# Running sums of a selective scan: out of the product array, into a DMA that lands beside the mask

## The chip, the cores and the metric

The kernel runs on all 8 cores of one Trainium2 chip. The time is the device time of the slowest core in microseconds (us). The cores don't exchange data: each takes one half (32 tiles of 128 frames) of one of the four sequences and runs the same program.

## The reference

One layer over x (4 x 8192 x 1024) with 16 learned tokens ahead: `h = h + W_out [retention || SSD]`, then `h = h + W2 relu(W1 norm(h))^2`, then a last norm. Both mixers read one projection of `norm(h)`. The change is in the SSD mixer (16 heads, 4 groups, state 128, chunks of 64 in the reference; the kernel scans in tiles of 128, which is the same sum), cut here to what matters:

```
dt   = softplus(dt_raw + dt_bias) * valid
a_cs = cumsum(dt * a)                               # the running sums, per head
lmat = exp(where(causal, a_cs[l] - a_cs[s], -inf))  # 128 x 128 per head and tile
cb   = C . B                                        # per group
y_diag = (cb * lmat) @ (x dt)
states = B^T @ (x dt exp(a_cs[-1] - a_cs));  h = exp(a_cs[-1]) h + states
y_off  = (C . h_prev) * exp(a_cs)
```

So for each full tile the kernel needs, for each of 16 heads, a 128 x 128 matrix that has `a_cs[l]` along its free axis on every partition; the value per partition (`-a_cs[s]` plus the log of dt) goes in as the bias of the exponential. Entries with l < s must come out as 0.

## The kernel before

A core works in four stages, each in an order written out by hand for each engine (`pe`, `act`, `dve`, `pool`, `sp`), with semaphores between them.

1. **Retention** (0 to about 800 us): 33 short tiles (NP, only k and v, since they only feed the state), then 32 full ones (NF; about 15.8 us each). In a full tile TensorE does `rproj` for q, k, v, g, and between them `scores`, `attend`, `outer` of the tile before. SP's queue turns q and k by DMA (`qT`, `kT`, L415 and L417), and turns the normed rows two tiles ahead (L370). GpSimd (POOL) adds the halves of the rotation (`add`, L574), and issues the loads of the next stage's weights: `issue_to`, two of 256 KB (written) a tile in the first twelve full tiles (L544).
2. **SSD over the short tiles**: `sproj`, `conv` and states of the 33 short tiles in pairs u = 0 to 17; beside it `f_step` works out the running sums of all full tiles at once (`piece` on TensorE, `take_piece` on DVE) and, up to now, cuts them into three bf16 parts (`splits`) that one DMA turns into `aT`.
3. **SSD scan over the 32 full tiles** (1097 to about 1840 us; about 23.7 us a tile, index j). TensorE's order in a tile (L1138 on): select 0 and 1, cb, sproj, outp(j-2, 0), select 2 and 3, outp(j-2, 1), ydiag 0, yoff 0, ydiag 1, yoff 1, sproj, conv, fstates, two more sproj and conv, zproj 0, conv, zproj 1. `select(j, g)` (L1011) is 4 products of a 64-row choosing matrix `sel` with the 64 rows of `aT`: it sums the three parts of a head's running sums and the mask (-30000 where l < s in steps of 8) into one PSUM bank, for 4 heads. ACT's `spread(j, g)` (L1396) takes the exponential of each head from that bank into `LT`; then DVE's `mask` (L1804, C.B times the triangle) and `mt` (L1811: `min` with BIG, times the masked C.B) make the left operand of ydiag. ACT's order: spread 0, 1, take (L1354), y_norm(j-1, 0) (L1418), spread 2, 3, y_norm(j-1, 1), then takes and silus (L1378) of the next pair, y_sq(j) (L1407) and the gate silus (L1386). DVE's: mask, mt 0, mt 1, residual, mt 2, mt 3, weigh_x (L1797), residual (L1819), y_off (L1826), y_add (L1834), y_off, y_add, tap of the conv, state (L1840). conv(u+1, b0) (L954) uses the PSUM bank that the second y_off has to leave. POOL's: one cast of w_ff1 or w_ff2 (j < 16; L548, L551), decay (L632), four halos (L625), gate 0 and 1 (L640), rs4 (L646, L648).
4. **Feed-forward**, from about 1865 us, with both matrices in bf16 (`w1_scr`, `w2_scr` in DRAM, written by those casts) loaded at the end of stage 3 (`load_w1` L659, `load_w2` L663), paced by TensorE.

## Time and profile before

| | |
|---|---|
| three runs | 2779.97, 2780.92, 2944.32 us; median 2780.92 |
| profiled execution | 2780.45 us; span of its slowest core 2778.9 us |
| spans of the 8 cores | 2767.1 to 2778.9 us, mean granted clock 0.990 to 0.994 |
| busy in the span | PE 2684.7 us (97%), weight loads 1803.8 (65%), DVE 1223.1 (44%), ACT 1342.2 (48%), POOL 986.4 (35%) |
| chain that ended last | PE 90%, DMA 3%, DVE 2%, issue 2%; L1011 has 1.2% |
| DMA | 293.95 MB, mean 106 GB/s |

The span runs from the first to the last instruction of a core; the execution's own time is 1.55 us longer. The busy time of PE is modelled (matmuls overlap), so two matmuls that follow each other closely count as no gap; a gap shows more safely in the weight loads (PEld). Line numbers are those of the kernel before.

### The profile page before, as it was taken

How to read it: one execution, taken by the hardware profiler on the slowest of the kernel's cores; microseconds unless marked ns; L12 is line 12 of the kernel's file. 1: busy time of each engine (PE TensorE's matmuls, PEld its weight loads, DVE VectorE, ACT ScalarE, POOL GpSimd, SP SyncE). 2: the span in 40 equal slices, each digit the busy share in tenths (PEclk: the TensorE clock that was granted, in tenths of full speed). 3: DMA queues.
4: the chain of work that ended last, by engine and by line, in shares of the span. 5: the costliest groups of instructions: out<-in, count | busy, mean ns of one | idle time of the engine just before them, and what ended most of it. 6: DMA issues, size and time to landing. Idle time of an engine off the chain costs nothing.

```text
span 2778.9 us, 66313 instructions; the slowest of 8 cores (2767.1 to 2778.9 us)
## 1 busy us (share of the span) xinstructions
PE 2684.7 (97%) x23448; PEld 1803.8 (65%) x23668; DVE 1223.1 (44%) x2280; ACT 1342.2 (48%) x3062; POOL 986.4 (35%) x1358
## 2 busy tenths in 40 slices
PE   6999999999989999999999999979999999999998
PEld 3445455555568887666666666656767676767775
DVE  3335677777665556555555555531111111111111
ACT  4555544444445555777777777742323232322221
POOL 4444555555532111222222222243434333333332
PEclk9999999999999999999999999989999999999999
DMA  9997787454536535565764343473111111111111
GB/s 189 179 181 159 147 164 145 124 128 123 120 77 114 105 77 123 106 144 132 153 134 107 88 107 88 107 232 110 44 51 47 51 47 51 47 51 47 51 47 35
DMA packets 412354, 293.95 MB, mean 106 GB/s; under 512 B 343680, under 2 KB 352128, under 8 KB 411520
## 3 DMA queue, kind: packets, MB, share of 16 engines
q1 hardware_dynamic: 395552, 237.23, 35.5%
q0 software_dynamic: 16480, 52.47, 10.0%
q8 instruction: 198, 3.24, 0.5%
q14 instruction: 124, 1.02, 0.1%
HBM read 183.10 MB, written 75.76 MB: 93 GB/s over the span
## 4 chain that ended last, share of the span: by engine, by line
PE 90%; DMA 3%; DVE 2%; issue 2%; ACT 1%; POOL 1%; SPq 0%; DVEq 0%; POOLq 0%; ACTq 0%
PE ps L765 21%; PE ps L1214 16%; PE ps L1195 16%; PE ps L929 14%; PE ps L1047 8%; PE ps L954 5%; PE ps L966 4%; DMA arena<-w_scr 1%; PE ps L1011 1%; PE ps L786 1%; DMA arena<-arena 1%; PE ps L841 0%; PE ps L1082 0%; PE ps L1079 0%; PE ps L824 0%
## 5 line engine op out<-in xcount | busy, mean ns | idle before, releaser
L765 PE MATMUL ps<-arena 128*128 128x512 bf16 x2947 | 662.8, 379 | 10.9 <-DVE arena L1547 4.5
L765 PEld LDWEIGHTS ps<-arena 128*128 128x128 bf16 x3040 | 292.0, 98 | 342.1 <-issue 8.1
L1195 PE MATMUL ps<-arena 128*128 128x128 bf16 x8192 | 465.5, 220 | 11.1 <-DMA arena<-w_scr 10.6
L1195 PEld LDWEIGHTS ps<-arena 128*128 128x128 bf16 x8192 | 462.6, 98 | 18.8 <-issue 11.4
L735 POOL TENSOR_TENSOR arena<-arena 128x512 bf16<-128x512 bf16 x256 | 278.9, 1089 | 542.7 <-ACT arena L1496 542.7
L929 PE MATMUL ps<-arena 128*128 128x256 bf16 (+1 forms) x3712 | 443.6, 274 | 3.1 <-DMA arena<-hnT_scr 2.9
L1496 ACT ACTIVATE arena<-ps 128x512 bf16<-128x512 f32 x256 | 151.8, 594 | 604.0 <-PE ps L1195 521.6
L1214 PE MATMUL ps<-arena 128*128 128x512 bf16 x1985 | 438.9, 379 | 4.3 <-DMA arena<-w_scr 1.0
L929 PEld LDWEIGHTS ps<-arena 128*128 128x128 bf16 x3712 | 361.9, 99 | 47.3 <-issue 4.0
L1214 PEld LDWEIGHTS ps<-arena 128*128 128x128 bf16 x2048 | 199.0, 98 | 235.5 <-issue 1.4
L1782 DVE SCALAR_TENSOR_TENSOR ps<-arena,ps 128x256 f32<-128x256 bf16 (+1 forms) x464 | 202.4, 482 | 234.2 <-PE ps L954 233.4
L1378 ACT ACTIVATE arena<-ps,arena 128x256 bf16<-128x256 f32 (+1 forms) x464 | 193.0, 467 | 184.8 <-DVE ps L1782 184.6
L574 POOL TENSOR_TENSOR arena<-arena 128x512 bf16<-128x512 f32 x194 | 246.9, 1276 | 86.1 <-DVE arena L1547 82.7
L1047 PE MATMUL ps<-arena 128*128 128x512 bf16 x992 | 227.0, 382 | 2.7 <-DVE arena L1863 0.9
L1257 ACT ACTIVATE arena<-ps,arena 128x128 bf16<-128x128 f32 x520 | 149.0, 375 | 155.4 <-PE ps L765 142.3
L1546 DVE TENSOR_TENSOR arena<-ps,arena 128x512 f32<-128x512 f32 x194 | 133.5, 688 | 184.3 <-PE ps L765 143.4
L954 PE MATMUL ps<-arena 128*128 128x256 bf16 (+1 forms) x1392 | 189.7, 272 | 10.9 <-ACT arena L1354 4.9
L1354 ACT ACTIVATE arena<-ps 128x512 bf16<-128x512 f32 (+1 forms) x232 | 138.7, 598 | 106.9 <-PE ps L929 101.5
L640 POOL TENSOR_TENSOR arena<-arena 128x512 f32<-128x512 f32 x64 | 74.0, 1157 | 323.4 <-DVE arena L1834 323.4
L1940 DVE SCALAR_TENSOR_TENSOR arena<-arena 128x1024 f32<-128x1024 f32 x32 | 59.9, 1873 | 287.6 <-POOL arena L727 287.6
L1047 PEld LDWEIGHTS ps<-arena 128*128 128x128 bf16 x1024 | 98.2, 98 | 112.5 <-issue 3.9
L954 PEld LDWEIGHTS ps<-arena 128*128 128x128 bf16 x1392 | 132.4, 98 | 42.6 <-issue 19.7
(164 smaller groups left out, 2872.8 us busy)
## 6 DMA issues: line engine op xcount, KB each, us to landing
arena<-xin SPq DMA_DIRECT2D x97, 512.0 KB, 4.7
hnT_scr<-arena SPq DMA_DIRECT2D x65, 256.0 KB, 3.7
arena<-hnT_scr SPq DMA_DIRECT2D x65, 256.0 KB, 3.7
w_scr<-w_ff POOLq DMA_DIRECT2D x16, 1024.0 KB, 8.5
hmid_scr<-arena SPq DMA_DIRECT2D x32, 512.0 KB, 2.7
arena<-hmid_scr SPq DMA_DIRECT2D x32, 512.0 KB, 3.6
out<-arena SPq DMA_DIRECT2D x32, 512.0 KB, 2.9
arena<-w_in POOLq DMA_DIRECT2D x56, 256.0 KB, 6.2
```

The costliest lines, as they stand in the source:

```text
L574: e.tensor_tensor(out=dst, in0=tA[c % 2], in1=tB[c % 2], op=ALU.add).then_inc(S["r_add"], 1)
L735: e.tensor_tensor(out=flat(uT[(U + j) % 2][:, 4 * g:4 * g + 4, :]), in0=relu[n % 2], in1=relu[n % 2], op=ALU.mult).then_inc(S["c_u"], 1)
L765: m = e.matmul(bank(pbank(c)), lhsT=hnT[i % 3][:, kc, :], rhs=wR[:, kc, c0:c0 + 512], start=(kc == 0), stop=(kc == 7))
L929: m = e.matmul(o, lhsT=wx[:, kc, c0:c0 + T], rhs=rhs, start=(kc == 0), stop=(kc == 7), skip_group_check=True)
L954: m = e.matmul(bank(VBANK[n])[:, k * 256 + off:k * 256 + 256], lhsT=diag[:, blk * 3 + w, :], rhs=xcb[:, blk, w + off:w + 256], start=(w == ...
L1047: m = e.matmul(bank((4, 7)[h]), lhsT=lhs, rhs=wO[:, kc, h * 512:(h + 1) * 512], start=(kc == 0), stop=(kc == 15))
L1195: m = e.matmul(bank((0, 1, 6)[n % 3])[:, k * T:(k + 1) * T], lhsT=w1g[g][:, kc, k * T:(k + 1) * T], rhs=h2T[j % 2][:, kc, :], start=(kc == ...
L1214: m = e.matmul(bank((3, 5)[h]), lhsT=uT[(U + j) % 2][:, fc, :], rhs=w2f[fc][:, h * 512:(h + 1) * 512], start=(fc == 0), stop=(fc == 31))
L1257: m = e.activation(out=v[i % 2][:, hd * DK:(hd + 1) * DK], in_=bank(pbank(c))[:, k * T:(k + 1) * T], func=AF.Copy, scale=sc)
L1378: e.activation(out=o, in_=src, func=AF.Silu, bias=C("cb")[:, blk:blk + 1]).then_inc(S["s_silu"], 1)
L1496: e.activation(out=relu[n % 2], in_=bank((0, 1, 6)[n % 3]), func=AF.Relu).then_inc(S["c_relu"], 1)
L1782: m = e.scalar_tensor_tensor(out=o, in0=xcb[:, blk, 3 + off:259], scalar=C("cw")[:, blk * 4 + 3:blk * 4 + 4], in1=o, op0=ALU.mult, op1=ALU ...
```

## The change

Three parts.

- **The running sums are spread by DMA in f32.** `piece` has one more product for each of the four pieces of 8 full tiles, with the operands exchanged, so that the running sums come out turned (rows are tile and head, 128 of them). DVE copies them to `aTs`, SP writes them to a DRAM scratch `aT_scr` and waits for that. Then for each tile SP issues four DMAs that put 4 heads' sums (2 KB) onto all 128 partitions, 256 KB each, into `ab[g]`. For tile j+1 they go out within tile j, each after the spread that last read its buffer. GpSimd's new `keep(j+1)` adds -1e30 where l < s: four passes over 128 x 512 f32, between the gates of tile j and rs4(j). `spread` then reads `ab[g]` from SBUF and waits for `keep`.
- **What falls away**: `select` and its operands (512 products of 128 columns), the splits on DVE, their turn and the loads of `sel`, the triangle in `mask` (now a copy) and the `min` in `mt`.
- **The casts of w_ff1 and w_ff2** (16 DMAs from DRAM to DRAM, 1 MB written each) are issued by POOL in full tiles 13 to 28 of the retention, one each, instead of in the first 16 tiles of the scan.

In the scan SP's order within a tile changes: the load of the next pair's rows and the four new DMAs stand ahead of `load_yr`, `turn_ys`, `store_h`, `load_res`.

```diff
@@ host_constants: cstb
-    cstb = np.concatenate([np.eye(T), U, I8], axis=1)
+    cstb = np.concatenate([np.eye(T), (U - 1.0) * 1e30], axis=1)
@@ buffers
-    aT = at(166144, [NF // 2, T], BF16)
+    ab = [at(176384, [4, T], F32), at(180480, [4, T], F32), at(166144, [4, T], F32), at(168192, [4, T], F32)]
-    sel = [at(176384, [8, T], BF16), at(180480, [8, T], BF16)]
+    aTs = at(98400, [4, T], F32)
@@ sp
-            def load_sums():
-                e.wait_ge(S["r_yst"], 16 * NF)
-                e.wait_ge(S["r_PT"], 2 * NF)
-                for h in range(2):
-                    e.dma_start(out=flat(sel[h]), in_=sel_d[:, h * 8 * T:(h + 1) * 8 * T]).then_inc(S["sel"], 16)
-                e.wait_ge(S["b_v"], BV["splits"])
-                e.dma_start_transpose(out=aT, in_=flat(splits)).then_inc(S["b_aT"], 16)
+            def load_sums(j):
+                if j == 0:
+                    e.wait_ge(S["r_yst"], 16 * NF)
+                    e.wait_ge(S["r_PT"], 2 * NF)
+                    e.wait_ge(S["r_Sbf"], NF)
+                    e.wait_ge(S["b_aT"], NPF)
+                    for k in range(NPF):
+                        c0, c1 = PIECES_F[k]
+                        e.dma_start(out=aT_d[c0 * 16:c1 * 16, :], in_=aTs[0:(c1 - c0) * 16, k, :]).then_inc(S["b_aTd"], 16)
+                    e.wait_ge(S["b_aTd"], 16 * NPF)
+                for g in range(4):
+                    if j > 0:
+                        e.wait_ge(S["s_LT"], 4 * (j - 1) + g + 1)
+                    src = aT_d[j * 16 + 4 * g:j * 16 + 4 * g + 4, :].rearrange("h t -> (h t)").unsqueeze(0).to_broadcast([T, 4 * T])
+                    e.dma_start(out=flat(ab[g]), in_=src).then_inc(S["s_ab"], 16)
@@ sp, scan
+                if t == 1 and u + 2 < U:
+                    load_pair(u + 2)
+                if j < NF - 1:
+                    load_sums(j + 1)
                 load_yr(j)
...
-                if t == 1 and u + 2 < U:
-                    load_pair(u + 2)
@@ pool
                 elif i < N:
-                    issue_to(min(40, 16 + 2 * (i - NP + 1)))
+                    t = i - NP + 1
+                    issue_to(16 + 2 * t if t <= 12 else min(56, 40 + t - 12))
+            def keep(j):
+                e.wait_ge(S["s_ab"], 64 * (j + 1))
+                for g in range(4):
+                    e.tensor_tensor(out=ab[g], in0=ab[g], in1=later.unsqueeze(1).to_broadcast([T, 4, T]), op=ALU.add).then_inc(S["s_am"], 1)
@@ pool, scan (keep(0) stands ahead of the loop)
                 for h in range(2):
                     gate(j, h)
                 if j < NF - 1:
+                    keep(j + 1)
                     rs4(j)
@@ pe, piece
+                    e.matmul(bank(7)[0:w, 0:T], lhsT=src[:, c0 * 16:c1 * 16], rhs=C("U"), start=True, stop=True, skip_group_check=True)
@@ pe, yoff: the waits of select(j, 1) now stand here; scan
-                select(j, 0)
-                select(j, 1)
                 cb(j)
...
-                select(j, 2)
-                select(j, 3)
@@ act, spread
-                e.wait_ge(S["s_sel"], 4 * j + g + 1)
+                e.wait_ge(S["s_am"], 4 * j + g + 1)
...
-                    m = e.activation(out=LT[:, h, :], in_=bank(5 + g % 2)[:, k * T:(k + 1) * T], func=AF.Exp,
+                    m = e.activation(out=LT[:, h, :], in_=ab[g][:, k, :], func=AF.Exp,
                                      bias=nb[:, j * 16 + h:j * 16 + h + 1])
@@ dve: the eight passes of splits are gone from f_step; take_piece is followed by
+                    e.tensor_copy(out=aTs[0:w, k - 2, :], in_=bank(7)[0:w, 0:T]).then_inc(S["b_aT"], 1)
@@ dve, mask and mt
-                e.tensor_tensor(out=cbm, in0=bank(3).rearrange("p (g n) -> p g n", g=4), in1=tri.unsqueeze(1).to_broadcast([T, 4, T]),
-                                op=ALU.mult).then_inc(S["s_mask"], 1)
+                e.tensor_copy(out=cbm, in_=bank(3).rearrange("p (g n) -> p g n", g=4)).then_inc(S["s_mask"], 1)
-                e.scalar_tensor_tensor(out=lt, in0=lt, scalar=BIG, in1=cbm[:, g, :].unsqueeze(1).to_broadcast([T, 4, T]),
-                                       op0=ALU.min, op1=ALU.mult).then_inc(S["s_MT"], 1)
+                e.tensor_tensor(out=lt, in0=lt, in1=cbm[:, g, :].unsqueeze(1).to_broadcast([T, 4, T]), op=ALU.mult).then_inc(S["s_MT"], 1)
```

## Rows read from the trace of the kernel before

**Rows 1.** Windows: stretch, length, busy us (instructions) by engine, clock, DMA share, GB/s

```profile
1120.00:1476.00 356.00, 348.35 (x2772) 236.91 (x2800) 205.20 (x343) 257.71 (x678) 101.02 (x167) 0.99 0.63 138
1476.00:1808.00 332.00, 328.38 (x2607) 222.34 (x2634) 192.65 (x322) 239.70 (x631) 85.63 (x142) 1.00 0.40 97
```

**Rows 2.** Line L551, the casts of w_ff2, POOL: ns min/median/max, first to last start

```profile
L551 POOL DMA_DIRECT2D w_scr<-w_ff x8: 607/616/625, 1285.5 to 1451.6; - x8
```

**Rows 3.** Waits, 1142 to 1800 us: engine, line, releaser, total us, times, longest

```profile
POOL arena L646 <- ACT arena L1407: 177.5, 27, 6.9
...
ACT arena L1396 <- PE ps L1011: 29.3, 28, 1.4
PEld ps L1011 <- issue: 23.7, 56, 0.4
PEld ps L954 <- issue: 11.0, 28, 0.7
```

**Rows 4.** Timeline, one full tile of the scan: start, us, engine, line, operation, count, idle before

```profile
1517.09 0.84 ACT L1378 ACTIVATE arena<-ps,arena 128x256 bf16<-128x256 f32 x2 [0.99 <-DVE ps L1782]
...
1522.45 0.45 PEld L1011 LDWEIGHTS ps<-arena 64*128 64x128 bf16 x8 [0.42 <-issue]
...
1523.05 0.24 PEld L1024 LDWEIGHTS ps<-arena 128*128 128x128 bf16 x4
...
1524.59 2.18 ACT L1396 ACTIVATE arena<-ps,arena 128x128 bf16<-128x128 f32 x8
...
1527.08 0.96 ACT L1418 ACTIVATE arena<-arena 128x256 bf16<-128x256 f32 x2
...
1529.20 2.18 ACT L1396 ACTIVATE arena<-ps,arena 128x128 bf16<-128x128 f32 x8 [1.16 <-PE ps L1011]
...
1531.55 0.69 DVE L1811 SCALAR_TENSOR_TENSOR arena<-arena 128x512 bf16<-128x512 bf16 x1 [0.34 <-ACT arena L1396]
...
1535.28 0.68 DVE L1826 TENSOR_TENSOR arena<-ps,arena 128x512 f32<-128x512 f32 x1
...
1536.08 0.57 PEld L954 LDWEIGHTS ps<-arena 128*128 128x128 bf16 x6 [0.38 <-issue]
```

**Rows 5.** Groups by form, ACT, whole span: count, busy us, mean ns, idle before

```profile
L1396 ACT ACTIVATE arena<-ps,arena 128x128 bf16<-128x128 f32 x512 | 139.4, 384 | 33.3 <-PE ps L1011 32.9
...
L1378 ACT ACTIVATE arena<-ps,arena 128x256 bf16<-128x256 f32 x452 | 189.2, 470 | 177.7 <-DVE ps L1782 177.5
...
L1418 ACT ACTIVATE arena<-arena 128x256 bf16<-128x256 f32 x128 | 61.0, 558 | 1.8 <-POOL arena L648 1.8
```

**Rows 6.** Line L850, running-sum products, PE: ns min/median/max

```profile
L850 PE MATMUL ps<-arena x18: 179/275/275, 345.5 to 894.9; 128*128 128x128 f32 x16, 128*128 128x16 f32 x2
```

**Rows 7.** Groups by form, POOL, whole span

```profile
L640 POOL TENSOR_TENSOR arena<-arena 128x512 f32<-128x512 f32 x64 | 74.0, 1157 | 323.4 <-DVE arena L1834 323.4
```

**Rows 8.** DMA issues: KB each, median us from issue to landing

```profile
arena<-sel SPq DMA_DIRECT2D x2, 256.0 KB, 4.2
```

**Rows 9.** Timeline, one full tile of the retention: turn of k, then scores

```profile
615.66 1.23 SPq L417 DMA_TRANSPOSE arena<-arena  x1
...
624.23 0.65 PEld L811 LDWEIGHTS ps<-arena 128*128 128x128 bf16 x8
```

**Rows 10.** Line L417, turn of k, 493 to 749 us, no loads beside it

```profile
DMA to landing us min/median/max: 3.1/3.2/3.6
```

**Rows 11.** Line L417, turn of k, 340 to 429 us, beside the loads of w_in

```profile
DMA to landing us min/median/max: 5.6/6.5/8.7
```

**Rows 12.** Line L446, turn of the retention's rows, 1120 to 1452 us, casts beside it

```profile
DMA to landing us min/median/max: 4.1/7.6/10.0
```

**Rows 13.** Line L446, 1476 to 1785 us, no casts beside it

```profile
DMA to landing us min/median/max: 3.3/4.1/5.7
```

**Rows 14.** Timeline of POOL at the end of the scan

```profile
1827.05 0.20 POOL L646 TENSOR_SCALAR arena<-arena 128x4 f32<-128x4 f32 x1 [2.74 <-ACT arena L1407]
```

**Rows 15.** Chain of waits, 1840 to 1870 us

```profile
1842.69 22.24 DMA arena<-w_scr
```

More of the change, by code:

```diff
@@ L24 @@
 D_FF = 4096
-BIG = 3.0e38
 def _cst_layout(NP):
@@ L35, in _cst_layout @@
     return lay, off
-CSTB_N = 128 + 128 + 16
+CSTB_N = 128 + 128
 def host_constants(NP):
@@ L59, in host_constants @@
     U = (np.arange(T)[:, None] <= np.arange(T)[None, :]).astype(np.float32)
-    sel = np.zeros((T, 16, T))
-    for k in range(T):
-        if k % 64 < 48:
-            sel[k, k % 16, :] = 1.0
-        else:
-            sel[k, :, :] = np.where(k % 64 - 48 < np.arange(T) // 8, -30000.0, 0.0)[None, :]
-    I8 = (np.arange(T)[:, None] // 8 == np.arange(16)[None, :]).astype(np.float32)
-    cstb = np.concatenate([np.eye(T), U, I8], axis=1)
-    return dict(U=U, kd=kd, vs=vs.reshape(T, -1), G=G, G2=G * G / DK, sdec=[float(v) for v in sdec], sel=sel.reshape(T, -1).astype(ml_dtypes.bfloat16),
+    cstb = np.concatenate([np.eye(T), (U - 1.0) * 1e30], axis=1)
+    return dict(U=U, kd=kd, vs=vs.reshape(T, -1), G=G, G2=G * G / DK, sdec=[float(v) for v in sdec],
                 cstb=cstb.astype(ml_dtypes.bfloat16), DT=DT.reshape(T, -1).astype(ml_dtypes.bfloat16))
 SEM_NAMES = (
-    "cst", "cstb", "dtt", "sel", "wk0", "wk1", "wk2", "wk3", "wk4", "wk5", "wk6", "wk7", "wdt", "wv0", "wv1", "wv2", "wv3", "wv4", "wv5", "wv6", "wv7", "wqg", "wS", "wO", "w1b", "w2b",
+    "cst", "cstb", "dtt", "wk0", "wk1", "wk2", "wk3", "wk4", "wk5", "wk6", "wk7", "wdt", "wv0", "wv1", "wv2", "wv3", "wv4", "wv5", "wv6", "wv7", "wqg", "wS", "wO", "w1b", "w2b",
     "k_sc", "v_sc", "qg_sc", "S_sc", "O_sc", "w1_0", "w1_1", "w1_2", "w1_3", "w1_4", "w1_5", "w1_6", "w1_7",
@@ L230, in build_program @@
     ident = cstb[:, 0:128]
-    tri = cstb[:, 128:256]
-    I8 = cstb[:, 256:272]
+    later = cstb[:, 128:256]
     nw = C("nw")
@@ L331, in build_program @@
         ["p_neg", "p_abs", "p_sp", "p_dt", "p_da", "p_shift", "p_zero"] + [f"p_sum{d}" for d in LEVELS] + ["p_tot", "p_rel", "p_w"] +
-        ["f_neg", "f_abs", "f_sp", "f_max", "f_da", "f_rel", "f_nb", "f_w", "f_pad", "f_hi", "f_r1", "f_mid", "f_r2", "splits"])}
-    BV["end"] = BV["splits"]
+        ["f_neg", "f_abs", "f_sp", "f_max", "f_da", "f_rel", "f_nb", "f_w"])}
+    BV["end"] = BV["f_w"]
     BA = {n: k + 1 for k, n in enumerate(["p_e", "p_l", "p_x", "f_e", "f_l", "f_ln", "f_ea", "f_ed", "f_x"])}
@@ L680, in pool @@
                         load_wO(u)
+            keep(0)
             for j in range(NF):
@@ L990, in pstates @@
                 states(i, 1, 4)
-            def select(j, g):
-                if j == 0 and g == 0:
-                    e.wait_ge(S["b_aT"], 16)
-                    e.wait_ge(S["sel"], 32)
-                if g == 0 and j > 0:
-                    e.wait_ge(S["s_H"], 2 * j + 2)
-                if g == 0 and j == 0:
-                    e.wait_ge(S["r_y"], NF)
-                if g == 1:
-                    if j > 0:
-                        e.wait_ge(S["s_ym"], 2 * j)
-                        e.wait_ge(S["s_silu"], 2 * min(ZB[j] - 3, NB0[U]))
-                    else:
-                        e.wait_ge(S["s_silu"], 2 * NB0[UP + 1])
-                if g >= 2:
-                    e.wait_ge(S["s_LT"], 4 * j + g - 1)
-                r = slice(64 * (j % 2), 64 * (j % 2) + 64)
-                for k in range(4):
-                    h = 4 * g + k
-                    m = e.matmul(bank(5 + g % 2)[:, k * T:(k + 1) * T], lhsT=sel[h // 8][r, h % 8, :], rhs=aT[r, j // 2, :],
-                                 start=True, stop=True, skip_group_check=True)
-                m.then_inc(S["s_sel"], 1)
             def cb(j):
@@ L1089, in yoff @@
                     e.wait_ge(S["s_Hbf"], j + 1)
-                e.wait_ge(S["s_LT"], 4 * j + 3 + h)
+                    if j == 0:
+                        e.wait_ge(S["r_y"], NF)
+                elif j > 0:
+                    e.wait_ge(S["s_ym"], 2 * j)
+                    e.wait_ge(S["s_silu"], 2 * min(ZB[j] - 3, NB0[U]))
+                else:
+                    e.wait_ge(S["s_silu"], 2 * NB0[UP + 1])
                 for k in range(2):
```

33 lines of the change are left out of this document (15 added, 18 removed).

## The prediction

> **What bounds the kernel now.** I read the windows first. In the two halves of the scan PE is busy 348.35 of 356 us and 328.38 of 332, and with 0.63 or 0.40 of the DMA engines busy alike [rows 1]. So the casts, which stand in the first half, cost the scan nothing, and taking them out there gains nothing. A tile takes (1451.6 - 1285.5) / 7 = 23.73 us, by the casts that POOL issues once a tile [rows 2]. But a busy PE hides short waits, so I went on to the waits [rows 3] and to one tile in order of time [rows 4]. ACT waits 29.3 us in 28 tiles for the second pair of select, 1.05 us a tile; PE's weight loads stand 0.42 us ahead of each select; and 28 times, about 0.39 us each, ahead of L954, the conv. The tile shows why: conv's weight load starts at 1536.08, behind y_off on DVE, which ends at 1535.28 + 0.68 = 1535.96 [rows 4]. So each tile has two paths that meet at this conv: PE's own instructions (ready 0.38 us early), and the one that holds it up, from the gate silu over the table load, 16 exponentials, mt, weigh_x, residual, y_off on DVE. On the second one PE's share is only ACT's wait for select.
>
> **Taking select out, PE's path.** From the end of the weight loads ahead of it (1522.45 - 0.42 = 1522.03) to cb's first (1523.05) there are 1.02 us [rows 4]; about 0.2 of that is the streaming gap that stays. So a pair of selects costs some 0.8 us, 1.6 us a tile, and in 28 tiles 45 us. That is the gain if PE alone set the pace, and below 2%.
>
> **The same on the path that binds.** Without select the second eight exponentials start as soon as y_norm lets them: its second instruction starts 0.96 - 0.558 = 0.40 us after its first [rows 4, 5], the next could start 0.40 later, at 1527.88. In that tile ACT waited 1.16 us by the row but 1529.20 - 1527.88 = 1.32 by these starts; for the mean tile I take 1.05 + 0.16 = 1.21 us. That is the whole gain where nothing else changes.
>
> It does change: the exponentials now read f32 from SBUF instead of PSUM. No row shows an exponential of 128 columns from SBUF. Today eight take 2.18 us, so they start (2.18 - 0.384) / 7 = 0.257 us apart [rows 4, 5]. One bound is no difference. The other is the whole difference in duration at 256 columns, y_norm from SBUF at 558 ns against silu from PSUM at 470: +0.088 us each [rows 5]. The nearest rows are the starts of such pairs: 0.96 - 0.558 = 0.40 us from SBUF, 0.84 - 0.470 = 0.37 from PSUM [rows 4, 5], +0.03 us. I take +0.03 for 15 starts and +0.09 once, for the last one's end: 0.54 us. A tile gains 1.21 - 0.54 = 0.67 us; 28 tiles 18.8 us. With no difference it is 1.21 x 28 = 34 us, with +0.088 it is (1.21 - 16 x 0.088) x 28 = -5.5 us, a loss. PE's path, 1.6 us shorter, comes about 1.3 us early at the conv and then waits.
>
> The Trainium skill speaks against this part of the change (VectorE: DVE Perf Modes, the section on the TRN2 errata): an instruction of ScalarE with its source in SBUF has a fixed cost of 224 cycles against 172 from PSUM, at 1.2 GHz. That would be 43 ns each, an estimate from that page, 0.69 us a tile, and a gain of 14.5 us in 28 tiles instead of 18.8. By the 88 ns of duration the trace agrees in sign; by the 30 ns between starts it is a little milder.
>
> **What does not lie on that path.** mask becomes a copy from the same 512 columns of PSUM: at most the 0.68 us that such a DVE pass takes now [rows 4], behind ACT's table load and first exponentials, so nothing; had that cover gone, it would be the same 0.68. mt without `min` still reads LT and f32 C.B: the same 0.69 us [rows 4]. In the first two tiles outp is missing, select comes in time for ACT, and they only get dearer: 2 x 16 x 0.03 = 1 us. The eight DVE passes of splits lie beside TensorE's stage 2: nothing. Four more f32 products like L850 (0.275 us [rows 6]) on PE: +1 us.
>
> **keep on POOL.** Four passes over 128 x 512, f32 with bf16, like the gate: 4 x 1.157 = 4.6 us a tile [rows 7]. They stand behind gate 1 and ahead of rs4, decay and the halos. There POOL waits 177.5 us in 27 tiles for y_sq, 6.6 us each [rows 3], so keep fits with 2 us to spare. Uncovered, what passes 6.6 us would delay rs4, y_norm, and then halo and take. It must be ready at the next table load's end, over 10 us after gate 1.
>
> **The four DMAs.** 256 KB each. The load of sel, as large, lands in 4.2 us [rows 8]; four in a row, each behind a spread, the last issued after the second eight exponentials. From there to the next tile's first one there are 23.7 - (1531.38 - 1524.59) = 16.9 us; less 4.6 for keep leaves 12 us for landing. SP waits in the meantime; behind it stand load_yr (wanted two tiles on), turn_ys (now about 2 us later, wanted at the next outp), store_h, load_res, and the turn of x and B late in the tile. None is short of time. The next pair's load moves ahead, to the tile's start. Cost nothing; a landing over 12 us costs its excess in each of 31 tiles.
>
> **The casts in the retention.** POOL issues one in 0.616 us [rows 2], and only r_ry stands behind it, which waits for DVE's sum anyway. The question is the turn of k: SP issues it at 615.66, scores load it at 624.23, so it may take 8.5 us [rows 9]. Alone it lands in 3.2 us [rows 10]; beside two loads of w_in, issued at the same moment, in 6.5, at most 8.7 [rows 11]. A cast moves twice as much. Beside casts the turn of the retention's rows lands in 7.6 (at most 10.0) instead of 4.1 [rows 12, 13]; only every other one meets a cast, so I take 5.1 to 5.9 us for meeting one. k then lands in 8.3 to 9.1 us: 0 to 0.6 us late, 16 times; near the lower end, 2 us in all.
>
> **The end of the scan.** There POOL waits only 2.74 us ahead of rs4 [rows 14], so keep delays rs4 and the weight loads behind it by 4.6 - 2.7 = 1.9 us. Feed-forward waits for such a load (22.24 us in the chain [rows 15]). The waits of the last two tiles for select go, which could give it back or not: bounds -2 to +6, I take +2.
>
> **Sum.** -18.8 + 1 + 1 + 2 + 2 = -12.8 us. From the profiled execution's 2780.45 (0.5 below the median of 2780.92, so the same thing) that is 2767.6 us, -0.5%.
>
> **Rivals.**
> 1. *The read from SBUF costs nothing.* The wait of 1.21 us goes in full: 34 - 1 - 2 - 2 = 29 us gained, 2751 us. For it: within one instruction ACT streams alike from both. Against: 88 and 30 ns in the rows. Chance 0.17.
> 2. *The read costs its full 88 ns.* +5.5 in 28 tiles, +2.8 in the first two, +5 for the rest: 2794 us, slower than before. It decides from 1.21 / 16 = 0.076 us an instruction on; only y_norm's duration speaks for it, its starts against. Chance 0.11.
> 3. *The cast makes k late.* Place: the wait of scores. Every us beyond 8.5 costs 16 us. At the 8.7 of [rows 11] plus another 3.3 (a cast is double the loads of w_in) it is 12.0: 3.5 x 16 = 56 us, and 2780.45 - 14.8 + 56 = 2822 us. At 9.5 it is 2782, no gain left. Against: a turn beside a cast has taken at most 10.0. Chance 0.12, mostly near the lower figure.
> 4. *The spread DMAs land late*, over 12 us after issue, since 128 partitions read the same 2 KB, or SP is held up. At 14 us: 2 x 31 = 62 us, 2830; at 15, 2861. Nothing in the rows is near. Chance 0.06.
>
> The forecast itself has 0.50, with 2759 to 2777 as its own range; 0.04 is left for waits that I don't see.
>
> **Numbers.** Range 2748 to 2800: rival 1 and 2 inside, half of rival 3; what is left out is the upper half of 3, rival 4 and a bit on each side, under 0.2. About 2% (56 us) is what a measurement of this kernel can tell from no change. Faster by that would need more than select's whole 45 us on PE: 0.03. Slower by it (2836 and above): rival 4 and the tail of 3, 0.06. Within: 0.91.
>
> **What would show it.** In the changed profile: a tile of 23.0 to 23.1 us; the wait of L1396 for select gone, eight exponentials in about 2.4 us instead of 2.18; the gap ahead of the conv grown from 0.39 to 1.3 us or so; keep at 1.16 us a pass, in POOL's old wait for y_sq; the turn of k in tiles 13 to 28 landing in 8 to 9 us and PE barely waiting at scores; the spread DMAs landing in 4 to 7 us. Wrong would prove: the gap at the conv not growing while the tile shrinks by 1.2 us or more (rival 1, or PE's path had bound), ACT waiting for keep (rival 4, or keep slower than the gate), retention tiles 13 to 28 longer than 15.8 us (rival 3).

## The result, and the profile after

The changed kernel takes 2855.05 us by the median of its four runs (2817.87, 2817.88, 2892.21, 3046.19); the kernel before, in the same series, 2780.44 us (2779.93 to 2944.32). The comparison leaves out the runs in which the chip itself ran slower; what is left gives a ratio of 1.0135, 95% interval 1.0106 to 1.0165. So the change costs about 37 us, which is clear of zero and below 2%. The prediction said 2767.6 us, in a range of 2748 to 2800: the sign was wrong and the time lies outside the range.

| | before | after |
|---|---|---|
| profiled execution | 2780.45 us | 2817.87 us |
| span of the slowest core | 2778.9 | 2816.3 (core 2) |
| spans of the 8 cores | 2767.1 to 2778.9 | 2788.3 to 2816.3 |
| mean granted clock of the cores | 0.990 to 0.994 | 0.984 to 0.990 |
| PE busy in the span | 2684.7 us | 2661.8 us |

The stages can be cut out of every core's trace by the first and last matmul of a line: scores for the retention's full tiles, C.B for the scan.

| us, core 2 (all cores) | before | after |
|---|---|---|
| retention, first to last scores | 495.6 (495.1 to 497.0) | 554.6 (528.5 to 554.6) |
| from there to the first C.B | 303.5 (303.0 to 307.9) | 304.5 (303.6 to 304.7) |
| scan, first to last C.B | 726.3 (726.3 to 728.1) | 707.4 (705.0 to 707.4) |
| from there to the end | 953.9 (940.9 to 953.9) | 949.6 (948.0 to 957.9) |

The scan gained 18.9 us on core 2. The retention lost 59.0 there (59.2 by the moment at which it ends). The whole loss stands where only the casts were changed.

Two windows of core 2 after, the retention's tiles with a cast and the scan; columns as in [rows 1]:

```profile
500.00:760.00 260.00, 220.14 (x1326) 111.05 (x1352) 156.94 (x378) 97.02 (x208) 114.36 (x144) 0.93 0.79 153
1200.00:1840.00 640.00, 616.16 (x4718) 418.63 (x4772) 392.42 (x636) 489.71 (x1257) 293.83 (x388) 1.00 0.57 143
```

The first of these windows before:

```profile
500.00:760.00 260.00, 258.26 (x1691) 136.04 (x1723) 194.19 (x472) 122.83 (x263) 135.63 (x165) 1.00 0.49 122
```

In 260 us PE went from 258.26 busy to 220.14, its granted clock from 1.00 to 0.93, and the DMA engines' share from 0.49 to 0.79. The waits of the retention after, with those of PE (engine, line, releaser, total us, times, longest), name the place:

```profile
PE ps L819 <- DMA arena<-arena: 41.2, 16, 6.6
```

L819 is scores, and the transfer is the turn of k, now L406 (L417 before). Its own rows from 485 to 790 us, 16 tiles, are these: ns that SP needs to issue it, then landing. [Rows 10] is its answer before.

```profile
L406 SPq DMA_TRANSPOSE arena<-arena x16: 1231/1232/2570, 490.2 to 783.9; - x16
...
DMA to landing us min/median/max: 9.1/11.0/15.3
```

Before, it landed in 3.1 to 3.6 us. One tile in order of time shows how (start, us, engine, line, idle before):

```profile
681.46 1.23 SPq L404 DMA_TRANSPOSE arena<-arena  x1
...
683.30 0.61 POOL L550 DMA_DIRECT2D w_scr<-w_ff  x1
683.44 2.57 SPq L406 DMA_TRANSPOSE arena<-arena  x1
...
686.26 10.49 SPq L359 DMA_TRANSPOSE arena<-arena  x1
...
698.96 1.01 PE L819 MATMUL ps<-arena 128*128 128x128 bf16 x8 [6.58 <-DMA arena<-arena]
```

POOL issues the cast at 683.30 and SP the turn of k at 683.44, so the two are in flight together. SP then needs 10.49 us to issue the next turn, that of the hidden rows (L359); over the 16 tiles it needs 6.4 to 10.5 us. The same turn's row after, and one of it before (L370 there), undisturbed:

```profile
L359 SPq DMA_TRANSPOSE arena<-arena x16: 6395/8005/10489, 491.7 to 785.4; - x16
```

```profile
617.15 1.23 SPq L370 DMA_TRANSPOSE arena<-arena  x1
```

The chain that ended last has this turn of k as one piece:

```profile
683.44 15.28 DMA arena<-arena
```

The eight products of scores behind that wait take 1.01 us where eight took 0.61 before, and the window around them has half the clock, the 1.2 GHz level:

```profile
698.00:700.00 2.00, 1.01 (x8) 0.99 (x10) 0.28 (x1) 0.00 (x0) 0.00 (x0) 0.50 1.31 347
700.00:705.00 5.00, 4.81 (x30) 2.52 (x30) 2.79 (x5) 0.07 (x1) 0.78 (x1) 0.83 0.32 118
```

So the 59.0 us of the retention on this core are 41.2 of waiting and a rest of 17.8, 1.1 us a tile, for which the lowered clock is the one thing the rows show. The other cores wait 24.1 (core 5) to 36.5 us (core 3) in as many places.

In the scan after (core 2, 1200 to 1840 us) the by-form groups of ACT and POOL, which answer to [rows 5, 7], and the waits, which answer to [rows 3], are:

```profile
L1390 ACT ACTIVATE arena<-arena 128x128 bf16<-128x128 f32 x448 | 136.6, 388 | 0.3
...
L1412 ACT ACTIVATE arena<-arena 128x256 bf16<-128x256 f32 x112 | 50.1, 495 | 0.0
```

```profile
L646 POOL TENSOR_TENSOR arena<-arena 128x512 f32<-128x512 f32 x109 | 127.4, 1200 | 0.0
L640 POOL TENSOR_TENSOR arena<-arena 128x512 f32<-128x512 f32 x54 | 62.4, 1156 | 278.3 <-DVE arena L1821 278.3
```

```profile
POOL arena L652 <- ACT arena L1401: 56.6, 28, 4.2
...
PEld ps L968 <- issue: 18.6, 27, 1.4
...
PEld ps L1015 <- issue: 15.3, 14, 1.3
PE ps L968 <- DVE arena L1813: 12.0, 14, 1.1
PE ps L1015 <- ACT arena L1372: 8.8, 14, 0.8
```

The exponentials (L1390) wait for nothing any more, neither for a product nor for GpSimd's mask (L646). GpSimd still has 56.6 / 28 = 2.0 us a tile to spare ahead of rs4. PE's weight loads now stand idle in two places, ahead of the conv (L968) and in every other tile ahead of C.B (L1015): (18.6 + 15.3) / 28 = 1.21 us a tile. From its line's first and last start, L654, once a tile, has a tile at (1828.4 - 1205.2) / 27 = 23.08 us:

```profile
L654 POOL TENSOR_TENSOR arena<-arena x28: 1018/1019/1020, 1205.2 to 1828.4; 128x4 f32<-128x4 f32 x28
```

### The profile page after: what moved, and what is told of

It reads as the page before. It is cut to its first block, busy times and chain, and to the rows that moved or that the text cites. A ratio compares the mean times of both kernels' runs of the same rounds, so it can differ in the third digit from the quotient of the medians.

```text
span 2816.3 us, 65558 instructions; the slowest of 8 cores (2788.3 to 2816.3 us)
## 1 busy us (share of the span) xinstructions
PE 2661.8 (95%) x22944; PEld 1780.6 (63%) x23164; DVE 1236.7 (44%) x2278; ACT 1355.1 (48%) x3062; POOL 1128.9 (40%) x1486
## 3 DMA queue, kind: packets, MB, share of 16 engines
q0 software_dynamic: 16480, 52.47, 10.5%
## 4 chain that ended last, share of the span: by engine, by line
PE 77%; DMA 10%; ACT 4%; DVE 4%; issue 3%; POOL 2%; SPq 0%; DVEq 0%; ACTq 0%; POOLq 0%
PE ps L773 16%; PE ps L1208 15%; PE ps L1189 15%; PE ps L943 12%; DMA arena<-arena 7%; PE ps L1038 7%; PE ps L968 5%; PE ps L980 2%; ACT arena L1372 1%; ACT arena L1401 1%; POOL arena L573 1%; DMA hmid_scr<-arena 1%; DVE arena L1813 1%; PE ps L819 1%; DVE arena L1541 1%
## 5 line engine op out<-in xcount | busy, mean ns | idle before, releaser
L773 PE MATMUL ps<-arena 128*128 128x512 bf16 x2947 | 677.9, 385 | 10.1 <-DVE arena L1541 2.9
L1208 PE MATMUL ps<-arena 128*128 128x512 bf16 x1985 | 438.9, 379 | 4.2 <-DMA arena<-w_scr 0.9
L1038 PE MATMUL ps<-arena 128*128 128x512 bf16 x992 | 226.9, 382 | 5.6 <-DVE arena L1850 3.9
L968 PE MATMUL ps<-arena 128*128 128x256 bf16 (+1 forms) x1392 | 190.4, 272 | 20.6 <-DVE arena L1813 13.0
L968 PEld LDWEIGHTS ps<-arena 128*128 128x128 bf16 x1392 | 132.7, 98 | 52.8 <-issue 29.4
```

The source lines that it names most:

```text
L773: m = e.matmul(bank(pbank(c)), lhsT=hnT[i % 3][:, kc, :], rhs=wR[:, kc, c0:c0 + 512], start=(kc == 0), stop=(kc == 7))
L968: m = e.matmul(bank(VBANK[n])[:, k * 256 + off:k * 256 + 256], lhsT=diag[:, blk * 3 + w, :], rhs=xcb[:, blk, w + off:w + 256], start=(w == ...
L1038: m = e.matmul(bank((4, 7)[h]), lhsT=lhs, rhs=wO[:, kc, h * 512:(h + 1) * 512], start=(kc == 0), stop=(kc == 15))
L1208: m = e.matmul(bank((3, 5)[h]), lhsT=uT[(U + j) % 2][:, fc, :], rhs=w2f[fc][:, h * 512:(h + 1) * 512], start=(fc == 0), stop=(fc == 31))
```

## The experiments

All of them are compared with the kernel before on their own chip and in their own series: 2782.54 us for the first four, 2783.05 for the next four, 2784.03 for the last two. A cast is whole where it writes 1 MB and half where it writes 512 KB. Two of the expectations say that in the changed kernel's code the scan's casts stood in the first 14 tiles (and one in 1.75 tiles in the run with halves); the code has them in the first 16, so one a tile, and one in two tiles. The arguments stand with these numbers. All stages are those of the table above, read from one profiled execution of each kernel.

**1. Only the running sums: the casts back where they were.**

```diff
-                    t = i - NP + 1
-                    issue_to(16 + 2 * t if t <= 12 else min(56, 40 + t - 12))
+                    issue_to(min(40, 16 + 2 * (i - NP + 1)))
```

> The changed kernel with the 16 casts of w_ff1 and w_ff2 back in the first 16 tiles of the scan; everything else stays. Theory A (the casts hold up the turn of k in the retention; the rest of the change is worth what the prediction summed): the retention ends where it ended before, some 59 us earlier than in the changed kernel, the scan keeps its gain of 19 us, so about 2817.9 - 59 = 2759 us, ratio 0.992 to before. Rival B (the scan gained only because the casts had left it, or the spread DMAs and the casts get in each other's way there): 2775 to 2785 us.

Measured: 2821.71 us, ratio 1.0131 (1.0105 to 1.0156), so both theories miss. The retention is back at 495.1 to 497.2 us on all cores, but the scan now takes 717.1 (core 2) to 769.2 us (core 5), 731.3 in the mean against 706.3 in the changed kernel. Undoing the harmful part doesn't undo the harm: beside the new loads of the running sums the same casts cost the scan 25.0 us in the mean of the cores and 62.9 on the worst; in the retention it was 46.3 and 58.9. Core 5, a stretch of two tiles (here L479 are the four loads of the sums, L424 the turn of x and B, and L1069 the first product of y's diagonal part, which here waits for that turn):

```profile
1299.88 10.67 SPq L424 DMA_TRANSPOSE arena<-arena  x2
...
1300.37 0.62 POOL L550 DMA_DIRECT2D w_scr<-w_ff  x1
...
1310.64 4.06 SPq L479 DMA_DIRECT2D arena<-aT_scr  x4
...
1314.26 0.22 PE L1069 MATMUL ps<-arena 128*128 128x128 bf16 x1 [4.12 <-DMA arena<-arena]
...
1328.95 0.61 POOL L550 DMA_DIRECT2D w_scr<-w_ff  x1
...
1332.62 7.12 SPq L479 DMA_DIRECT2D arena<-aT_scr  x4
```

It is the picture of the retention again: a cast is issued, and what SP issues beside it takes several us to issue. POOL's mask now waits for its sums as well, and PE for the turn (1110 to 1500 us):

```profile
POOL arena L645 <- DMA arena<-aT_scr: 39.0, 11, 13.8
...
PE ps L1069 <- DMA arena<-arena: 17.7, 3, 7.5
```

**2. Only the casts moved, the running sums as before.**

```diff
-                    issue_to(min(40, 16 + 2 * (i - NP + 1)))
+                    t = i - NP + 1
+                    issue_to(16 + 2 * t if t <= 12 else min(56, 40 + t - 12))
```

> The kernel before with nothing changed but the place of the 16 casts: full tiles 13 to 28 of the retention. Theory A: the retention gets 59 us longer and nothing is given back, about 2780.4 + 59 = 2840 us; PE waits at scores in 16 tiles, 41 us in all. Rival B (part of the 59 us comes from the new scan's side, its wait order on SP or the scratch): clearly less, 2800 to 2820.

Measured: 2831.1 us, ratio 1.018 (1.0135 to 1.0226), between the two theories and nearer to A. The retention takes 523.5 to 548.8 us, the scan 726.0 to 728.8 as before. In it PE waits for the turn of k as in the changed kernel (core 3, here L812 is scores):

```profile
PE ps L812 <- DMA arena<-arena: 37.2, 16, 4.5
```

The move of the casts alone makes a loss as large as the retention's in the changed kernel (536.7 us in the mean of the cores, 542.0 there), and taking them out of the old scan gives nothing, as the prediction had it from [rows 1].

**3. The cast behind GpSimd's sum for ry, later in the tile.**

```diff
                 elif i < N:
-                    t = i - NP + 1
-                    issue_to(16 + 2 * t if t <= 12 else min(56, 40 + t - 12))
+                    issue_to(min(40, 16 + 2 * (i - NP + 1)))
                 j = i - 1 - NP
                 if j >= 0:
                     r_ry(j)
+                t = i - NP + 1
+                if i < N and t > 12:
+                    issue_to(min(56, 40 + t - 12))
```

> The changed kernel, casts still in full tiles 13 to 28 of the retention, but POOL issues each one behind r_ry instead of ahead of it, some 4 us later in the tile, when the turn of k should have landed. Theory A1 (what costs is only that cast and turn of k are issued at the same moment): the turn of k lands in 3 to 4 us, PE doesn't wait at scores, about 2760 us. Rival C (the retention's DMA engines are simply too full with a cast in each tile, wherever it stands): the turn of q or of the rows is late instead, and 2790 us or more remain.

Measured: 2803.16 us, ratio 1.0059 (1.0036 to 1.0082): rival C. On core 0 the retention costs nothing (495.5 us); on core 4 it takes 503.5, and up to 543.2 on core 3. There, on core 3, scores waits only four times between 480 and 860 us, but for up to 17.8 us. One such place:

```profile
511.20 0.63 POOL L547 DMA_DIRECT2D w_scr<-w_ff  x1 [0.21 <-issue]
...
513.92 12.43 SPq L346 DMA_DIRECT2D arena<-xin  x1
...
526.44 1.62 SPq L351 DMA_DIRECT2D arena<-aux  x1
...
527.00 0.61 POOL L547 DMA_DIRECT2D w_scr<-w_ff  x1 [0.20 <-issue]
...
528.21 8.47 SPq L404 DMA_TRANSPOSE arena<-arena  x1
...
536.77 3.79 SPq L406 DMA_TRANSPOSE arena<-arena  x1
```

Now the load of x (L346) takes 12.43 us to issue; ScalarE waits for such a load only twice in these tiles. The turn of q stands behind it on SP and is issued at 528.21, beside the next cast; scores then waits 10.06 us. So the place in the tile matters, but no place is safe: with DMA shares of 0.95 between 500 and 760 us, core 0 gets through and core 3 does not:

```profile
500.00:760.00 260.00, 258.26 (x1691) 136.05 (x1722) 194.89 (x474) 122.48 (x262) 145.26 (x179) 1.00 0.95 186
```

```profile
500.00:760.00 260.00, 239.24 (x1542) 123.66 (x1540) 173.79 (x420) 110.83 (x238) 131.74 (x163) 0.96 0.95 167
```

The first is core 0, the second core 3.

**4. Half the bytes a tile.** The 16 tiles of the retention get w_ff1 alone, as 16 halves; the eight whole casts of w_ff2 go back to the scan, one in two tiles.

```diff
-                    elif k < 48:
+                    elif k < 56:
                         kc = k - 40
-                        e.dma_start(out=w1_d[kc * T:(kc + 1) * T, :], in_=w_ff1[kc * T:(kc + 1) * T, :]).then_inc(S["w1b"], 16)
+                        e.dma_start(out=w1_d[kc * 64:(kc + 1) * 64, :], in_=w_ff1[kc * 64:(kc + 1) * 64, :]).then_inc(S["w1b"], 16)
...
-                    issue_to(40 + 16 * (j + 1) // (NF // 2))
+                    issue_to(56 + 8 * (j + 1) // (NF // 2))
```

> The changed kernel with casts of half the size: in tiles 13 to 28 of the retention 16 casts of 64 rows of w_ff1 (512 KB written each) at the old point of the tile, and the 8 of w_ff2 back in the scan. Theory A with its threshold (only what passes 8.5 us from issue costs): a turn of k lands in 3 + 4 = 7 us, PE waits hardly at all, about 2760 us. Rival D (the cost goes with the bytes): half of the 59 us stays, about 2788 us.

Measured: 2768.16 us (2765.93 to 2769.83), ratio 0.9949 (0.9934 to 0.9965), 14.4 us under the kernel before in its series: nearly the 12.8 us that the prediction had given to the change as it was, and near theory A. Retention 495.5 to 500.9 us, scan 705.4 to 709.2. On core 1, the slowest, the turn of k, 500 to 760 us:

```profile
L406 SPq DMA_TRANSPOSE arena<-arena x16: 1217/1218/2251, 508.6 to 748.9; - x16
...
DMA to landing us min/median/max: 3.7/7.2/9.8
```

With 7.2 us it lands below the 8.5 of [rows 9], and only three of the 16 make PE wait, 2.8 us in all. DMA's share is 0.80 on this core (0.72 to 0.76 on the others), as high as after the change; so what it was in the changed kernel, 0.79, is the share of a stage that has been slowed down to it.

**5. The mirror: w_ff2 whole in every second tile of the retention, w_ff1 as halves in the scan, one a tile.**

```diff
-                    issue_to(16 + 2 * t if t <= 12 else min(56, 40 + t - 12))
+                    issue_to(16 + 2 * t if t <= 12 else min(48, 40 + (t - 12) // 2))
...
-                if j < NF // 2:
-                    issue_to(40 + 16 * (j + 1) // (NF // 2))
+                if j < 16:
+                    issue_to(48 + j + 1)
```

and in `issue_to` the two matrices change places, w_ff1 being cast in halves.

> The kernel after, with the placement of the run with half casts turned round: the eight casts of w_ff2, whole (1 MB written), one in every second of the retention's tiles 14 to 28; the casts of w_ff1 as 16 halves, one in each of the scan's first 16 tiles. It tells the size of one cast from the number of bytes per tile, for both stages. Theory S (size): in the retention a cast that holds the DMA engines 10 us lands the turn of k issued beside it late whatever the tile before it did, so the eight tiles with one pay what they pay in the kernel after (2.6 us a tile, and about 1 us of half clock): retention 496 + 8 x 3.6 = 525 us on the slowest core; and in the scan halves cost nothing, 706 us. Total 2760 + 29 = 2789 us. Theory R (rate): what costs is that the next cast comes before SP's queue has caught up; with one cast in two tiles both stages stay at 496 and 706 and the total is 2760 to 2770 us. The two runs so far differ here: with one whole cast each 1.75 tiles the scan stayed at 705 to 709, which speaks for R, and the retention has not been tried.

Measured: 2782.51 us in the one run that can be compared, so without an interval. Scan 705.4 to 706.5 us, retention 506.9 to 516.4. Eight casts, one in two tiles, cost 11 to 21 us, 1.4 to 2.6 each; in the changed kernel sixteen cost 33 to 59, 2.1 to 3.7 each. Theory S is right that a whole cast at this place is paid even with a free tile behind it, and too high with its 3.6 us each; R is wrong for this place. Core 1 has eight waits for eight casts. The eight turns of k that are issued beside one land in 9.5 to 12.5 us each, the turns of the tiles between in 3.2 to 3.6:

```profile
PE ps L819 <- DMA arena<-arena: 15.8, 8, 3.8
```

With the same bytes in two tiles, whole casts take the retention to 511.9 us in the mean of the cores and halves (experiment 4) to 497.0.

**6. All casts whole in the scan, spread over 26 tiles.**

```diff
-                if j < NF // 2:
-                    issue_to(40 + 16 * (j + 1) // (NF // 2))
+                if j < 26:
+                    issue_to(40 + 16 * (j + 1) // 26)
```

together with the edit of experiment 1.

> The kernel after with all 16 casts whole and back in the scan, but spread over its tiles 1 to 26 (one each 1.6 tiles) instead of over the first 14 (16 in 14 tiles, 2821.7 us). Theory R (rate): beside the running sums' 1 MB a tile the DMA engines and SP's queue need the tile between two casts to catch up; the scan then is at 706 to 712 us on all cores, the retention at 496, and the total at 2759 to 2768 us: the casts need not have moved at all, only apart. Theory S (size): each cast costs its 2 to 3 us where it stands, 16 x 2.5 = 40 us, scan 746 us, total 2800 us.

Measured: the profiled run took 2778.62 us, another of those compared 2814.23; the ratio is 1.0049 (0.9962 to 1.0137), too wide to place it against before. The scan of the profiled run is 705.6 to 721.7 us by core, 713.6 in the mean, against 731.3 with one a tile (experiment 1) and 707.0 with eight, one in two tiles (experiment 4). In that one execution the spacing takes off most of the cost, as theory R had it, and 1.6 tiles are not quite enough; the run of 2814.23 us left no trace that would show whether it holds each time. Core 7 pays in a single wait of PE, 11.8 us, and in the mask's waits for its sums:

```profile
POOL arena L645 <- DMA arena<-aT_scr: 35.3, 11, 7.4
...
PE ps L1069 <- DMA arena<-arena: 11.8, 1, 11.8
```

**7. The same bytes in the same tiles, in halves.** Each of the 16 tiles gets one half where the whole cast stood and one behind ry.

```diff
-                    issue_to(16 + 2 * t if t <= 12 else min(56, 40 + t - 12))
+                    issue_to(16 + 2 * t if t <= 12 else min(71, 39 + 2 * (t - 12)))
                 j = i - 1 - NP
                 if j >= 0:
                     r_ry(j)
+                if i < N and i - NP + 1 > 12:
+                    issue_to(40 + 2 * (i - NP + 1 - 12))
```

with w_ff1 and w_ff2 both cast in halves.

> The kernel after, its 16 casts in the same 16 tiles of the retention and with the same bytes per tile, but each as two halves (512 KB written each): one where the whole cast stood, one behind GpSimd's sum for ry, some 11 us later in the tile. It holds the bytes and the number of tiles and changes only how long the DMA engines are taken at a stretch. Theory S (size of one): a half holds them some 6 us and no turn lands late for it, so the retention is back at 495 to 501 us on all cores and the total is 2760 to 2770 us. Theory B (bytes per tile: the 16 engines were busy 0.95 of the retention's tiles in the run with the cast behind ry, with drifts of up to 18 us): the sum of a tile's transfers is what breaks it, and halves change little: retention 515 to 545 us, total 2785 to 2815 us.

Measured: 2818.57 us by the median of four runs, 2810.1 in the quickest; ratio 1.0125 (1.0086 to 1.0164). Retention 506.9 to 540.1 us, 519.6 in the mean, against 542.0 in the changed kernel. Nearer to theory B in the total. The halves take off about half of the loss in the mean of the cores (23.9 us instead of 46.3 over the old 495.7), and leave 44 us on the worst. But the run doesn't part size from bytes as it was meant to: the second half is issued 4.5 to 5.1 us behind the first (641.71 and 646.47 on core 3), not some 11 as the expectation says, and a half alone takes 6.2 us to land (experiment 4), so the two overlap. What the runs together show is that both count: at half the bytes a tile, halves instead of whole casts save 14.9 us of the retention (511.9 to 497.0), and with halves, twice the bytes cost 22.6 (497.0 to 519.6). Core 3, 500 to 760 us, and its DMA issues by name (count, KB, median us to landing):

```profile
500.00:760.00 260.00, 234.00 (x1474) 119.55 (x1472) 170.21 (x409) 104.62 (x224) 133.69 (x170) 0.95 1.08 164
```

```profile
w_scr<-w_ff POOLq DMA_DIRECT2D x28, 512.0 KB, 8.1
...
arena<-arena SPq DMA_TRANSPOSE x42, 8.6
```

A share of 1.08, more than the whole, can only come from packets that are counted as busy beside each other; the DMA engines hardly rest in these tiles, and yet they move 164 GB/s, less than the 186 with which core 0 of experiment 3 lost nothing.

**8 and 9. y_norm behind the exponentials,** in experiment 4's kernel and in the kernel before. With the first wait of ACT gone, its own order on the path came into view.

```diff
-                if j > 0:
-                    y_norm(j - 1, 0)
                 spread(j, 2)
                 spread(j, 3)
                 if j > 0:
+                    y_norm(j - 1, 0)
                     y_norm(j - 1, 1)
```

> The run with half casts (2768.2 us), and in ScalarE's order for a scan tile the two y_norm of the tile before stand behind all four exponentials of the masks instead of around the third and fourth. In that run TensorE was busy 579.8 of 600 us of the scan, and its waits are for DVE L1813 and L968's tap, behind mask products (DVE L1799) that wait 88.3 us in 91 for the exponentials. Theory P: the mask product of the last groups is on the path, and comes about 0.5 us a tile earlier without a y_norm (0.495 us) ahead of it: scan 706 to 692 us, total 2754. Theory Q: TensorE's 20 us of idle in 600 come from elsewhere (GpSimd's sums and the taps), and the scan stays at 703 to 709: total 2768 us. Worse than that, by 5 to 10 us, if the turn of the normed y, now 0.5 to 1 us later, becomes the late one.

> The kernel before (2780 us) with the same reordering on ScalarE alone. The prediction took the scan of before to be bound by TensorE's own products with nothing of ScalarE on the path, so it says 726 us for the scan and 2780 in all, within 3. If ScalarE's order is on the path of the scan (theory P), the scan falls by 0.3 to 0.5 us a tile, 8 to 14 us, to 2766 to 2772 us. Together with the other run it tells whether the reordering is worth more with the sums' products gone than with them there.

The second of these gives the prediction otherwise than it stands: it had ACT's exponentials on the path that binds, held up by ACT's wait for select, and TensorE's own path 0.38 us ahead. A y_norm that moves out from ahead of that wait leaves the wait longer and gains nothing, which is what came.

Measured for the kernel with halves: 2754.77 us (2754.27 to 2759.51), ratio 0.9903 (0.9888 to 0.9919), with the scan at 693.0 to 694.5 us: theory P within 2 us. In the kernel before the same edit gives 2781.02 us, ratio 0.9992 (0.9976 to 1.0008), scan 724.4 to 726.9. The windows of the scan say why (1200 to 1780 us, first before with this edit on core 5, then the kernel with halves and this edit on core 0):

```profile
1200.00:1780.00 580.00, 576.14 (x4600) 387.44 (x4597) 337.45 (x562) 418.69 (x1103) 152.57 (x257) 1.00 0.56 117
```

```profile
1200.00:1780.00 580.00, 571.37 (x4417) 387.31 (x4415) 365.12 (x593) 447.83 (x1147) 277.13 (x362) 1.00 0.67 159
```

Before, PE is busy 0.993 of the scan, and what ACT's order could give goes into a longer wait for select: L1396 waits 46.3 us in 25 on core 5 with the edit, 25.2 in 24 on core 0 without it. Without select PE had 24 us of idle in 640 (core 2 after), and the reordering takes the scan from 707.0 to 693.6 us in the mean of the cores.

**10. Halves for w_ff2 as well, on top of experiment 8.**

```diff
-                if j < NF // 2:
-                    issue_to(40 + 16 * (j + 1) // (NF // 2))
+                if j < 16:
+                    issue_to(56 + j + 1)
```

> The best kernel so far (halves of w_ff1 in the retention, whole casts of w_ff2 in the scan, the two y_norm behind the exponentials: 2754.8 us), with the casts of w_ff2 as halves too, one in each of the scan's first 16 tiles. In that kernel the whole casts cost at most 0.9 us of the scan (693.0 to 694.5 us on its cores), so theory S says 2751 to 2756 us, no difference beyond the runs' own spread; if whole casts were costing hidden waits of SP's queue that TensorE does not show, 2748 us.

Measured: 2759.12 us, ratio 0.9912 (0.9897 to 0.9927), scan 692.9 to 694.7 us: no difference in the scan, as theory S had it. The total is 4 us over that of experiment 8, outside theory S's 2751 to 2756; on the slowest core it stands mostly behind the scan (959.0 us there, at most 955.2 in experiment 8), where the cores scatter. The best kernel stays that of experiment 8, about 28 us under the one before.

## Why the prediction was wrong

**The casts in the retention, the step that failed.** It put the turn of k at 8.3 to 9.1 us and the cost at 2 us. It was 11.0 us in the middle and 15.3 at most, and the cost 33 to 59 us by core. Experiment 2 shows that the casts' new place alone makes this loss. Three readings went into it:

- The slowdown was taken from another stage. Turn by turn on core 2, the seven turns of [rows 12] that met a cast had been issued within 1 us of it and landed in 9.1 to 10.0 us, the other seven in 4.1 to 6.1; so 5.1 to 5.9 us for meeting one was read rightly, for the scan. In the retention, with the cast issued 0.14 us ahead, it was 11.0 - 3.2 = 7.8. The row from the retention itself was named and not used: beside two loads of w_in, issued at the same moment, a turn lands in 6.5 us, at most 8.7 [rows 11], 3.3 and 5.5 over the 3.2 of [rows 10]. "A cast moves twice as much": that gives 9.8 in the middle and 14.2 at most, within 1.2 us of what was measured. The 3.3 us were used once, in rival 3, which the step then gave 0.12.
- The price per microsecond of waiting was right: (11.0 - 8.5) x 16 = 40 us, and PE waits 41.2. But nothing was put down for what follows each wait at the lowered clock, on core 2 another 17.8 us. And even the step's own bounds, 0 to 0.6 us late in 16 tiles, reach 9.6 us, where the sum has 2.
- SP's queue was taken to be free. The prediction looked at what SP issues in the scan and not at the retention, where the hidden rows' turn occupies SP for 6.4 to 10.5 us instead of 1.23. Experiments 1 and 3 show SP's own time to issue rise beside a cast for other transfers too, 12.43 us for a load of x. Everything behind it on SP is late too, which latency alone does not tell.

The Trainium skill (DMA: Bandwidth & Descriptors, the section on issuing engines that are not separate DMA queues) says that transfers of all issuing engines run on the same 16 DMA engines and interleave, and that issuing from several only saves a sequencer's time, usually small beside the transfer. By the first half the traces agree: a cast on POOL's queue slows turns on SP's from 3.2 to 11.0 us. For the second half they show an exception: SP's time to issue the rows' turn went from 1.23 to 8.0 us in the middle, beside a landing of 10.5.

**Rival 3** is what happened: the place (scores) and the mechanism were written down, with a chance of 0.12, mostly near its lower figure. That its 2822 us come so near to the measured 2817.9 is partly luck: it has 56 us of waiting, where PE waited 41.2 on core 2, and nothing for the other 17.8.

**Rivals 1 and 2**, the reading from SBUF. Eight exponentials take 2.44 us, so they start (2.44 - 0.388) / 7 = 0.293 us apart instead of 0.257: 36 ns, where the prediction took 30. For the last one's end it took 90 ns, and the duration grew by 4 (384 to 388). So 15 x 36 + 4 = 544 ns a tile, and the 0.54 us of the sum came out by two misses that offset each other, which is luck. It is neither nothing nor 88 ns a piece. The Trainium skill (VectorE: DVE Perf Modes, the section on the TRN2 errata) makes 43 ns of it, an estimate from that page; the trace's 36 lie between the prediction's 30 and that. The 88 ns rested on y_norm's duration, and that was not a fixed cost: after the change it is 495 ns instead of 558, with nothing changed in it.

**The scan's terms**, -18.8 and +1 for its first two tiles, came to -18.9 us on core 2, and -20.7 in the mean of the cores (727.0 to 706.3). The tile of 23.0 to 23.1 us is 23.08. The idle ahead of the conv did not grow to 1.3 us there, it is 0.69; but with the one ahead of C.B, which the prediction had not named, PE's weight loads are idle 1.21 us a tile. That is PE's shorter path waiting, as the prediction had it, in two places instead of one.

**keep on POOL, the four DMAs, mask, mt** cost nothing in the steady scan. keep takes 127.4 / 109 = 1.17 us a pass instead of 1.16 (its rows overlap a little, so their mean duration is 1.20) and has 2.0 us to spare, as forecast. The loads of the running sums land in 3.0 to 4.7 us, less than the 4 to 7 named. That holds only while no cast stands beside them: in experiment 1 POOL waits for them, up to 13.8 us at once. That is rival 4's place, and of the causes it names the second, SP held up.

**The four f32 products**, +1: the stretch between the retention and the scan grew by 1.0 on core 2 and by nothing in the mean of the cores.

**The end of the scan**, +2, bounds -2 to +6. From the last C.B to the end the mean of the cores went from 946.2 to 951.7 us, +5.5; core 2 is lower by 4.3 because it had been the highest before. The chain of core 2 after names what the step left out:

```profile
1860.23 12.32 DMA arena<-aT_scr
...
1872.69 0.11 POOL arena L646
...
1879.66 2.44 ACT arena L1390 x8
...
1883.63 21.91 DMA hmid_scr<-arena
```

The last tile's running sums land in 12.32 us, beside the weight loads of the feed-forward, and the mask and the exponentials stand behind them on the path. Only keep's 1.9 us had been counted. The 5.5 us belong to the running sums' part of the change: in the mean of the cores this stretch takes 951.0 to 954.0 us in all kernels that have it and 944.4 to 946.2 in the three that keep select. That they are made of this landing was not tried.

**What stays open.** Why cores differ so much in the same stage (495.5 and 543.2 us in experiment 3) was not settled: once a turn is late the tile's phase against the cast moves, and the traces show both kinds of tiles, but not what sends a core one way. Why meeting a cast costs a turn 7.8 us in the retention and 5.1 to 5.9 in the scan is open too. Nor was it tried what part of the cost is SP's issuing and what part the turn's own share of the DMA engines; no run separates them.

## What to carry to other kernels

Where a transfer is moved under a stage, add up what the DMA engines have to do in one tile of that stage, and take its slowdown from a row of that same stage in which two transfers are issued at the same moment, scaled by bytes. Look up what the same queue issues next: in these traces the issuing engine was held up as well, and everything in order behind it. The mean share of the DMA engines is no threshold: between 500 and 760 us the retention held at 0.71 to 0.80, and once at 0.95, and was slowed at 0.77 to 1.08; whole casts in every second tile were paid at 0.66 (core 1 of experiment 5, 485 to 790 us). And when one engine's wait has been removed, the order of the engine that is then on the path is worth another look: it gave 13 us that it did not give before.

## What the runs showed of the hardware

- SP's time to issue a DMA grew beside casts: a turn took 1.23 us undisturbed and 6.4 to 10.5 us as the second turn behind a cast of 1 MB, 4.6 us in the middle behind a half (core 1 of experiment 4); a 512 KB load of x 0.4 us and up to 12.43. The first turn behind the cast was mostly still issued in 1.23.
- A cast of 1 MB takes 8.5 us to land in the old scan, 10.3 in the retention (core 2, 500 to 760 us), 12.6 beside the running sums' loads (core 5 of experiment 1); these are medians. A half takes 6.2 us, and 8.1 where two come in a tile.
- In the 2 us around the end of a wait of PE of 6.58 us the granted clock is 0.50, in the next 5 us 0.83. Over the retention on core 2, 17.8 us were lost beside the 41.2 of waiting.
- DVE's cast of 128 x 1024 from f32 to bf16, which now lies beside GpSimd's mask, takes 1134 ns instead of 686 (after, then before):

```profile
L1835 DVE CAST arena<-arena 128x1024 bf16<-128x1024 f32 x28 | 31.8, 1134 | 0.0
```

```profile
L1848 DVE CAST arena<-arena 128x1024 bf16<-128x1024 f32 x25 | 17.2, 686 | 0.0
```

The Trainium skill (SBUF — State Buffer, who interferes with whom) says that a cast of DVE can take the port pair that it shares with GpSimd, and that whichever of the two has it blocks the other for a whole instruction. The trace agrees in sign with 448 ns; nothing is shown waiting for the cast between 1200 and 1840 us.
